# Retention scores moved ahead of the gate's last chunk, forget-gate products moved between the query chunks

## The chip, the cores and the metric

One Trainium2 chip, one core of it. The metric is the device time of one execution in microseconds. The five engines of the core (TensorE for matrix products, VectorE, ScalarE, GpSimd, and SyncE, which only issues transfers here) each run their own list of instructions in order and wait for each other on semaphores.

## The reference

Two blocks of two layers each work on a sequence of 256 tokens with 1024 features, in float32. The first block: an RWKV-7 time mix, a squared-relu MLP, forgetting attention, an MLP. The second block: multi-scale retention, an MLP, MoBA attention, an MLP. The change touches forgetting attention and retention:

```python
def shared_kv(x, kv_norm_g, kv_w, kv_f_bias, k_norm_g):
    h = rmsnorm(x, kv_norm_g)
    proj = h @ kv_w
    k = to_heads(proj[..., :D]); v = to_heads(proj[..., D:2 * D])
    f_logit = proj[..., 2 * D:] + kv_f_bias            # 16 columns, one a head
    k = rmsnorm(k, k_norm_g)
    c = jnp.cumsum(log_sigmoid(f_logit), over time)
# attention: softmax(q k / 8 + c[t] - c[s], causal) v,  q = rmsnorm(heads(h2 @ w_q))

def retention(h, w_in, w_out):          # 4 heads, keys of 256, values of 512
    q, k, v, g = jnp.split(h @ w_in, ...)
    q = retnet_rotary(q, pos); k = retnet_rotary(k, pos) * DK ** -0.5
    scores = (q k) * decay              # causal; the state of earlier chunks is added
    o = scores @ v
    o = o * lax.rsqrt(mean(o * o) + eps)
    return (o * silu(g)) @ w_out
```

## The kernel before, in words

**Large products.** Every weight matrix comes in units of 512 x 512 (1 MB). SyncE loads unit u into one of four raw buffers. ScalarE writes its high half, rounded to the type that TensorE multiplies fast (`hi_unit`, L404), into one of two buffers; VectorE subtracts to get the low half (`lo_unit`, L852). TensorE adds three products: high x high, high x low, low x high (`passes`, L1595). `hi_unit(u)` waits until TensorE has used unit u-2 up. A chunk is 512 output columns: with 1024 input features it takes two units. `chunk` (L1602) computes it into two of the accumulator banks 0 to 3, which alternate from chunk to chunk; it waits until the chunk before last is read out of them, and for the low half of each unit. `mid=(k, f)` calls f ahead of input tile k of 8.

**The order of work** is written out by hand, one list for each engine. `hi_upto(n)` and `lo_upto(n)` do all splits up to unit n-1 that are not done yet; where they stand in the list sets when a split can be done. `U0[name]` is the first unit of a matrix. `read_chunk` (L464, ScalarE) first does the next unit's high half, then waits for the end of the chunk and reads its two banks; with `ahead` it does one high half more before the reading.

**Forgetting attention.** TensorE's list (L2040 to L2061) is: fk 0, fk 1 (keys), fq 0, sums of squares of the keys' heads, fq 1, spread of the keys' roots over the features, fv 0, a wait until VectorE has multiplied the keys (`spread_read` 8), sums of the queries' heads, the products with the 16 gate columns (L2053, L2054, from `WFH` and `WFL`, the high and low halves of `wf`), one row of norm factors (`spread_row`, L1591), a wait for the gate's logits (`f_z`), spread of the queries' roots, fv 1, a wait for the queries' multiply and for four small transfers (`bias_in`), attention. Sums use bank 4, spreads banks 4 to 7, gate products banks 5 and 6.

VectorE (L1293 to L1339) makes the roots' reciprocals (`head_sums`, L998), the keys and queries times their roots and gains (L1309, L1330: 16 operations each), the gate's logits (L1317 to L1322), and, after ScalarE's exponential and logarithm (L765, L767), the cumulative sum (L1334 to L1337). GpSimd (L1526 to L1533) then puts two rows of ones under the queries and two rows of sums under the keys by four transfers, in this order.

**Retention.** TensorE's list: rq, rk, rv 0 to 3, rg 0 to 3, a wait for the last silu read of the gate (L2077), then for each head scores (L2085, banks 0 to 3, the same banks as the chunks) and values (L2094 to L2096). VectorE multiplies scores by the decay (`decay`, L1372), into two buffers in turn. ScalarE squares the values for the norm (`head_rms`, L792), VectorE finishes a head (`head_norm`, L1382). After two heads TensorE transposes them (`turn`, L1550), ScalarE and VectorE split the result (`turn_hi`, `turn_lo`), and chunk reo starts.

Of the kernel before, what the change touches and what calls it, by code (L numbers as in the profile page):

```python
# [18 lines left out]
F32 = mybir.dt.float32  # L19
F32R = mybir.dt.float32r  # L20
ACT = mybir.ActivationFunctionType
# [145 lines left out]
def build(nc, a, out):  # L167

    with ExitStack() as ctx:
        def sb(name, shape, dt=F32):  # L170
            return ctx.enter_context(nc.sbuf_tensor(name, shape, dt))
# [229 lines left out]
        def _(act):  # L401
# [146 lines left out]
            def head_squares(i, src):  # L548
                act.activation(KKSQ if i == 0 else fSQ, src, ACT.Square).then_inc(sq_ready, 1)
# [207 lines left out]
            act.wait_ge(fox_in, 16 * 3)  # L757
            act.activation(WFH, wf.rearrange("p k n -> p (k n)"), ACT.Copy).then_inc(wf_hi, 1)
# [5 lines left out]
            act.wait_ge(f_abs, 1)  # L764
            act.activation(fl[0:NH, :], fl[0:NH, :], ACT.Exp, scale=-1.0).then_inc(f_abs, 1)  # L765
            act.wait_ge(f_abs, 2)
            act.activation(fl[0:NH, :], fl[0:NH, :], ACT.Ln, bias=1.0).then_inc(f_ln, 1)  # L767
            fetch(ACT.Exp)
            read_chunk("fv", 1, by_token(fV))
# [19 lines left out]
            for n in range(4):  # L789
                read_chunk("rg", n, by_token(rG, ACT.Silu), True)  # L790

# [50 lines left out]
        def _(dve):  # L842
# [453 lines left out]
            stats("kv")  # L1296
            lo_upto(U0["fq"] + 4)
            head_sums(1, 1.0 / HD, 0.0)
            lo_upto(U0["fv"] + 2)
            dve.wait_ge(wf_hi, 1)  # L1300
            dve.tensor_tensor(WFL, wf.rearrange("p k n -> p (k n)"), WFH.bitcast(F32), ALU.subtract).then_inc(wf_lo, 1)
            dve.wait_ge(zeroed, 1)
            for b in range(4):
# [11 lines left out]
            dve.wait_ge(f_prod, 1)  # L1315
            dve.wait_ge(fox_in, 16 * 3)
            step(dve.tensor_copy(fc[0:NH, :], psum[5][0:NH, T:2 * T]))  # L1317
            step(dve.tensor_tensor(fz[0:NH, :], psum[5][0:NH, 0:T], fc[0:NH, :], ALU.add))
            step(dve.tensor_tensor(fz[0:NH, :], psum[6][0:NH, 0:T], fz[0:NH, :], ALU.mult))
            dve.tensor_scalar(fz[0:NH, :], fz[0:NH, :], fbias[0:NH, :], None, ALU.add).then_inc(f_z, 1)  # L1320
            dve.wait_ge(f_z, 1)
            dve.scalar_tensor_tensor(fl[0:NH, :], fz[0:NH, :], -1.0, fz[0:NH, :], ALU.mult, ALU.max)\  # L1322
                .then_inc(f_abs, 1)
            for b in range(4):
# [7 lines left out]
                ins.then_inc(spread_read, 1)  # L1332
            dve.wait_ge(f_ln, 1)
            step(dve.scalar_tensor_tensor(fz[0:NH, :], fz[0:NH, :], 0.0, fl[0:NH, :], ALU.min, ALU.subtract))  # L1334
            step(dve.memset(fl, 1.0))
            step(dve.tensor_tensor_scan(fc[0:NH, :], fl[0:NH, :], fz[0:NH, :], 0.0, ALU.mult, ALU.add))
            dve.tensor_scalar(negc[0:NH, :], fc[0:NH, :], -8.0, None, ALU.mult).then_inc(negc_ready, 1)  # L1337
            lo_upto(U0["fo"] + 1)
# [14 lines left out]
            for i, (name, dst) in enumerate((("rq", rQ), ("rk", rK))):  # L1353
                for n in range(2):
# [4 lines left out]
                    for j in range(2):  # L1359
# [8 lines left out]
                        if j == 0:  # L1368
                            lo_upto(ue + 2)
            lo_upto(U0["reo"])  # L1370

            def decay(h):  # L1372

                dve.wait_ge(scores, h + 1)
                if h >= 2:
                    dve.wait_ge(ret_prod, 2 * (h - 1))
                d = rDEC[:, h]
                dve.tensor_tensor(rPT[:, h % 2, 0:T], psum[h][:, 0:T], d, ALU.mult)
                dve.tensor_tensor(rPT[:, h % 2, T:T + P], psum[h][:, T:T + P], d[:, 0:P], ALU.mult)\
                    .then_inc(decayed, 1)  # L1380

# [85 lines left out]
        def _(pool):  # L1467
# [56 lines left out]
            pool.dma_start(SPREAD.rearrange("p k f -> p (k f)"), a["head_spread"]).then_inc(spread_in, 16)  # L1524
            pool.memset(fKP, 0.0).then_inc(zeroed, 1)
            pool.wait_ge(spread_read, 12)  # L1526
            for f in range(2):
                pool.dma_start(fQ2[f][HD * (1 - f):HD * (1 - f) + 1].rearrange("p k t -> p (k t)"), a["ones_row"])\
                    .then_inc(bias_in, 16)
            pool.wait_ge(negc_ready, 1)  # L1530
            for f in range(2):
                pool.dma_start(fKP[HD * (1 - f):HD * (1 - f) + 1, f:NH:2, :], negc[8 * f:8 * f + 8, :])\
                    .then_inc(bias_in, 16)  # L1533
# [15 lines left out]
        def _(pe):  # L1549
# [492 lines left out]
            chunk("fq", 0, "feature", 1, ready=lambda b: pe.wait_ge(turned_lo, SPLIT0[TI["fo"]]))  # L2042
            head_sums(1, fSQ)
            chunk("fq", 1, "feature", 1)
            head_spread(1, frn)
            chunk("fv", 0, "token")
            pe.wait_ge(spread_read, 8)
            head_sums(2, fSQ)
# [6 lines left out]
            spread_row(norm_rstd, 6, 0, NH).then_inc(f_prod, 1)  # L2055
            pe.wait_ge(f_z, 1)
            head_spread(2, frn)
            chunk("fv", 1, "token")
# [13 lines left out]
            for n in range(2):  # L2072
                chunk("rk", n, "feature")
            for name in ("rv", "rg"):
                for n in range(4):
                    chunk(name, n, "token")
            pe.wait_ge(acc_read["act"], READ_COUNT[CHUNK0["rg"] + 3][1])  # L2077
            pe.wait_ge(rotated, 2 * RET_H)

            def ret_scores(h):  # L2080
                for m in range(MT):

                    o = psum[h][:, 0:T] if m == 0 else psum[h][:, T:T + P]
                    for e in range(2):
                        ins = pe.matmul(o, rK[:, h, e, m * P:(m + 1) * P], rQ[:, h, e, m * P:T],  # L2085
                                        start=(m == 0 and e == 0), stop=(m == 1 and e == 1))
                ins.then_inc(scores, 1)

            def ret_values(h):

                pe.wait_ge(decayed, h + 1)
                v = rV[:, :, h * RET_DV:(h + 1) * RET_DV]
                pt, b = rPT[:, h % 2], RET_BANK[h]
# [5 lines left out]
            ret_scores(0)  # L2099
            for h in range(3):  # L2100
                ret_scores(h + 1)
                ret_values(h)
            ret_values(3)
            pe.wait_ge(ret_out, 4)
# [117 lines left out]
```

## Time and profile before

| | |
|---|---|
| median of 3 runs | 1507.8 us (1505.28 to 1509.13) |
| the profiled execution | 1507.7 us, of which 1505.9 from the first to the last instruction (the span) |
| mean granted TensorE clock | 0.98 of full speed |
| busy: TensorE | 1425.2 us, 95% of the span |
| busy: VectorE, ScalarE, GpSimd | 938.6, 701.6, 69.0 us |

The profile is of one execution. Times in its rows count from the first instruction. PE is TensorE, DVE VectorE, ACT ScalarE, POOL GpSimd. L1309 is line 1309 of the kernel; an instruction of a helper has the helper's line. Matrix products are pipelined, so that rows that follow each other overlap a little.

### The profile page before, as it was taken

How to read it: one execution, taken by the hardware profiler on the slowest of the kernel's cores; microseconds unless marked ns; L12 is line 12 of the kernel's file. 1: busy time of each engine (PE TensorE's matmuls, PEld its weight loads, DVE VectorE, ACT ScalarE, POOL GpSimd, SP SyncE). 2: the span in 40 equal slices, each digit the busy share in tenths (PEclk: the TensorE clock that was granted, in tenths of full speed). 3: DMA queues.
4: the chain of work that ended last, by engine and by line, in shares of the span. 5: the costliest groups of instructions: out<-in, count | busy, mean ns of one | idle time of the engine just before them, and what ended most of it. 6: DMA issues, size and time to landing. Idle time of an engine off the chain costs nothing.

```text
span 1505.9 us, 22246 instructions
## 1 busy us (share of the span) xinstructions
PE 1425.2 (95%) x9462; PEld 1222.1 (81%) x9462; DVE 938.6 (62%) x1286; ACT 701.6 (47%) x992; POOL 69.0 (5%) x62
## 2 busy tenths in 40 slices
PE   5997989799999989999999999999999999899998
PEld 5777888688888968788889987778888897678887
DVE  6667674566566586665667643656665667575565
ACT  4463232255445546554444345445454535454443
POOL 0004151100001000000000000000000000000000
PEclk9999999899999999999999999999999999999999
DMA  8320000455556431455566554255555544245552
GB/s 301 116 98 2 30 3 1 171 186 185 189 192 217 169 113 57 140 196 188 186 210 211 180 193 167 104 173 171 196 195 190 183 168 140 91 162 190 187 186 81
DMA packets 34660, 230.28 MB, mean 153 GB/s; under 512 B 4048, under 2 KB 4880, under 8 KB 7936
## 3 DMA queue, kind: packets, MB, share of 16 engines
q1 hardware_dynamic: 32752, 223.29, 43.0%
q0 software_dynamic: 1808, 5.56, 1.2%
q8 instruction: 75, 1.23, 0.3%
q14 instruction: 25, 0.20, 0.0%
HBM read 227.77 MB, written 1.05 MB: 152 GB/s over the span
## 4 chain that ended last, share of the span: by engine, by line
PE 84%; DVE 9%; ACT 4%; issue 2%; DMA 0%; SPq 0%; DVEq 0%; ACTq 0%
PE bank L1598 17%; PE bank L1599 16%; PE bank L1600 16%; PE bank L1674 15%; PE bank L1677 8%; DVE wlo L854 3%; ACT whi L408 2%; PE bank L1882 2%; PE bank L1560 1%; PE bank L1899 1%; DVE arena L1176 1%; ACT arena L566 1%; DVE arena L1309 1%; PE bank L1974 0%; PE bank L1822 0%
## 5 line engine op out<-in xcount | busy, mean ns | idle before, releaser
L854 DVE TENSOR_TENSOR wlo<-raw,whi 128x2048 fp32r<-128x2048 f32 x208 | 477.1, 2295 | 388.9 <-ACT whi L408 388.7
L408 ACT ACTIVATE whi<-raw 128x2048 fp32r<-128x2048 f32 x208 | 398.6, 1916 | 412.1 <-PE bank L1600 278.1
L1598 PE MATMUL bank<-whi,XHL 128*128 128x512 f32 x896 | 353.2, 394 | 8.9 <-DVE XHL L901 6.8
L1599 PE MATMUL bank<-wlo,XHL 128*128 128x512 f32 x896 | 350.7, 391 | 0.0
L1600 PE MATMUL bank<-whi,XHL 128*128 128x512 f32 x896 | 350.5, 391 | 0.0
L1674 PE MATMUL bank<-XHL,whi 128*128 128x512 f32 x1024 | 323.1, 397 | 2.2 <-DVE arena L929 2.2
L1677 PEld LDWEIGHTS bank<-XHL,wlo 128*128 128x128 f32 x1024 | 192.9, 188 | 45.2
L1598 PEld LDWEIGHTS bank<-whi,XHL 128*128 128x128 f32 x896 | 169.3, 189 | 47.2 <-issue 7.2
L1677 PE MATMUL bank<-XHL,wlo 128*128 128x256 f32 x1024 | 201.6, 278 | 0.0
L1600 PEld LDWEIGHTS bank<-whi,XHL 128*128 128x128 f32 x896 | 169.3, 189 | 35.8
L1599 PEld LDWEIGHTS bank<-wlo,XHL 128*128 128x128 f32 x896 | 169.4, 189 | 33.4
L1674 PEld LDWEIGHTS bank<-XHL,whi 128*128 128x128 f32 x1024 | 158.4, 189 | 5.3 <-DVE arena L929 3.0
L1598 PE MATMUL bank<-XHL,whi 128*128 128x256 f32 x512 | 147.8, 289 | 5.9 <-DVE XHL L1070 4.9
L1599 PE MATMUL bank<-XHL,whi 128*128 128x256 f32 x512 | 146.4, 286 | 0.0
L1600 PE MATMUL bank<-XHL,wlo 128*128 128x256 f32 x512 | 146.2, 286 | 0.0
L1598 PEld LDWEIGHTS bank<-XHL,whi 128*128 128x128 f32 x512 | 99.7, 195 | 8.3 <-issue 6.6
L1599 PEld LDWEIGHTS bank<-XHL,whi 128*128 128x128 f32 x512 | 99.9, 195 | 0.1
L1600 PEld LDWEIGHTS bank<-XHL,wlo 128*128 128x128 f32 x512 | 99.7, 195 | 0.0
L498 ACT ACTIVATE arena<-bank 128x256 f32<-128x256 f32 x128 | 47.8, 374 | 49.6 <-PE bank L1677 49.6
L503 ACT ACTIVATE XHL<-arena 128x256 fp32r<-128x256 f32 x128 | 46.0, 409 | 53.2 <-DVE arena L932 53.2
L932 DVE SCALAR_TENSOR_TENSOR arena<-arena 128x256 f32<-128x256 f32 x128 | 54.5, 425 | 4.4
L929 DVE TENSOR_TENSOR arena<-bank,arena 128x256 f32<-128x256 f32 x128 | 53.5, 418 | 0.0
(276 smaller groups left out, 1225.3 us busy)
## 6 DMA issues: line engine op xcount, KB each, us to landing
raw<-in_w_mlp SPq DMA_DIRECT2D x128, 1024.0 KB, 4.9
raw<-in_w_rv SPq DMA_DIRECT2D x8, 1024.0 KB, 5.0
raw<-in_w_rg SPq DMA_DIRECT2D x8, 1024.0 KB, 4.7
raw<-in_w_reo SPq DMA_DIRECT2D x8, 1024.0 KB, 4.8
raw<-in_w_k SPq DMA_DIRECT2D x4, 1024.0 KB, 12.0
raw<-in_w_v SPq DMA_DIRECT2D x4, 1024.0 KB, 5.2
raw<-in_w_r SPq DMA_DIRECT2D x4, 1024.0 KB, 4.8
raw<-in_w_rwo SPq DMA_DIRECT2D x4, 1024.0 KB, 4.8
```

Source lines behind the costliest of these rows:

```text
L408: act.activation(whi[:, u % SPLIT_RING], raw[:, u % RAW_RING], ACT.Copy).then_inc(hi_done, 1)
L498: act.activation(UPL[:, t % 4], psum[up_bank(t)][:, T:2 * T], ACT.Copy).then_inc(up_low, 1)
L503: act.activation(XH[:, KT + t % 8], HID[:, t % 4], ACT.Copy).then_inc(h_hi, 1)
L854: dve.tensor_tensor(wlo[:, u % SPLIT_RING], raw[:, u % RAW_RING], whi[:, u % SPLIT_RING].bitcast(F32), ALU.subtract).then_inc(lo_done, 1)
L929: dve.tensor_tensor(UPZ[:, t % 2], psum[up_bank(t)][:, 0:T], UPL[:, t % 4], ALU.add)\
L932: dve.scalar_tensor_tensor(HID[:, t % 4], UPZ[:, t % 2], 0.0, UPZ[:, t % 2], ALU.max, ALU.mult)\
L1598: pe.matmul(out_, xh[xs], wh[ws], start=start, stop=False)
L1599: pe.matmul(out_, xh[xs], wl[ws], start=False, stop=False)
L1600: return pe.matmul(out_, xl[xs], wh[ws], start=False, stop=stop_)
L1674: pe.matmul(bank[:, :], whi[:, u % SPLIT_RING, k2 + e, cols], XHL[:, kt + e].rearrange("p h t -> p (h t)"), start=(kt + e == 0), stop=False)
L1677: ins = pe.matmul(bank[:, 0:T], wlo[:, u % SPLIT_RING, k2 + e, cols], XH[:, kt + e], start=False, stop=(kt + e == KT - 1))
L1882: ins = pe.matmul(psum[bank][rows, p * HD:(p + 1) * HD], w[rows, f, p], x[rows, f, p], start=(p == 0), stop=(p == KT - 1))
```

## The change

Retention, TensorE: the scores of all heads stand between rg 2 and rg 3, in banks 4 to 7; the values of all heads behind rg 3. VectorE: `decay` writes four buffers in place of two, head 0 ahead of the split of unit rg+7, heads 1 to 3 behind it, and the splits of reo's first two units behind those. ScalarE reads rg 3 without the extra high half ahead.

Forgetting attention, TensorE: gate products and spread row stand between fq 0 and the keys' sums; the queries' sums stand in the middle of fv 0. VectorE: `WFL` and the logits stand behind the split of unit fq+3, ahead of the keys' root; the cumulative sum ahead of the keys' multiply; the queries' root behind it. ScalarE: exponential and logarithm stand ahead of the reading of fq 1, and it loads the table of the square root once more. GpSimd: the sums' transfers stand ahead of those of the ones. `WFH` and `WFL` get room of their own.

```diff
@@ memory
+        WFH, WFL = (sb(n, [P, KT * NH], F32R)[:, :] for n in ("wf_high", "wf_low"))
-        WFH, WFL = (XHL[:, KT, i, 0:KT * NH] for i in range(2))
-        rPT = at(19456, 2, 384)
+        rPT = [at(o, 384) for o in (19456, 19840, 17408, 17792)]
@@ ScalarE
             head_squares(1, fK)
+            act.wait_ge(fox_in, 16 * 3)
+            act.activation(WFH, wf.rearrange("p k n -> p (k n)"), ACT.Copy).then_inc(wf_hi, 1)
             read_chunk("fq", 0, by_feature(fQ))
             hi_upto(U0["fq"] + 4)
             head_roots(1)
+            act.wait_ge(f_abs, 1)
+            act.activation(fl[0:NH, :], fl[0:NH, :], ACT.Exp, scale=-1.0).then_inc(f_abs, 1)
+            act.wait_ge(f_abs, 2)
+            act.activation(fl[0:NH, :], fl[0:NH, :], ACT.Ln, bias=1.0).then_inc(f_ln, 1)
+            fetch(ACT.Sqrt)
             read_chunk("fq", 1, by_feature(fQ))
             act.wait_ge(acc_read["act"], READ_COUNT[CHUNK0["fq"] + 1][1])
             hi_upto(U0["fv"] + 2)
             act.wait_ge(sums_ready, 2)
             head_squares(2, fQ)
-            (the high half WFH stood here)
+            hi_upto(U0["fv"] + 3)
+            head_roots(2)
+            fetch(ACT.Exp)
             act.wait_ge(rstd_done, NORM0[TI["kv"]] + 1)
             read_chunk("fv", 0, by_token(fV))
             hi_upto(U0["fv"] + 4)
-            head_roots(2)
-            (exponential, logarithm and fetch(ACT.Exp) stood here)
             read_chunk("fv", 1, by_token(fV))
...
-                read_chunk("rg", n, by_token(rG, ACT.Silu), True)
+                read_chunk("rg", n, by_token(rG, ACT.Silu), n < 3)
@@ VectorE
             lo_upto(U0["fq"] + 4)
+            dve.wait_ge(wf_hi, 1)
+            dve.tensor_tensor(WFL, wf.rearrange("p k n -> p (k n)"), WFH.bitcast(F32), ALU.subtract).then_inc(wf_lo, 1)
+            dve.wait_ge(f_prod, 1)
+            (the five operations L1317 to L1322, to f_z and f_abs)
             head_sums(1, 1.0 / HD, 0.0)
             lo_upto(U0["fv"] + 2)
-            (WFL stood here)
+            dve.wait_ge(f_ln, 1)
+            (the four operations L1334 to L1337, to negc_ready)
             (the keys' multiply, L1309)
-            lo_upto(U0["fv"] + 4)
             head_sums(2, 1.0 / HD, 0.0)
-            (L1317 to L1322 stood here)
+            lo_upto(U0["fv"] + 3)
             for b in range(4):
                 (the queries' multiply, L1330)
+                if b == 0:
+                    lo_upto(U0["fv"] + 4)
-            (L1334 to L1337 stood here)
             lo_upto(U0["fo"] + 1)
...
-            lo_upto(U0["reo"])
+            lo_upto(U0["rg"] + 7)
             def decay(h):
                 dve.wait_ge(scores, h + 1)
                 if h >= 2:
-                    dve.wait_ge(ret_prod, 2 * (h - 1))
+                    dve.wait_ge(rotated, 2 * RET_H)
+                (two multiplies, now from psum[4 + h] into rPT[h])
             decay(0)
+            lo_upto(U0["reo"])
+            for h in range(1, RET_H):
+                decay(h)
+            lo_upto(U0["reo"] + 2)
             for h in range(3):
-                decay(h + 1)
-                if h == 0:
-                    lo_upto(U0["reo"] + 2)
                 head_norm(h)
@@ GpSimd: the two transfers of negc (behind zeroed and negc_ready) now stand ahead of
@@ the wait for spread_read 12 and the two transfers of ones_row
@@ TensorE
             chunk("fq", 0, "feature", 1, ready=lambda b: pe.wait_ge(turned_lo, SPLIT0[TI["fo"]]))
+            pe.wait_ge(fox_in, 16 * 3)
+            pe.wait_ge(wf_lo, 1)
+            (the 16 gate products, L2053 and L2054)
+            pe.wait_ge(rstd_done, NORM0[TI["kv"]] + 1)
+            spread_row(norm_rstd, 6, 0, NH).then_inc(f_prod, 1)
             head_sums(1, fSQ)
             chunk("fq", 1, "feature", 1)
+            pe.wait_ge(f_z, 1)
             head_spread(1, frn)
-            chunk("fv", 0, "token")
+            def query_sums():
+                pe.wait_ge(spread_read, 5)
+                head_sums(2, fSQ)
+            chunk("fv", 0, "token", mid=(4, query_sums))
             pe.wait_ge(spread_read, 8)
-            (head_sums(2), the gate products, the spread row and the wait for f_z stood here)
             head_spread(2, frn)
             chunk("fv", 1, "token")
...
-            (rg 3, a wait for its reading, then scores and values in turn stood here)
+            for n in range(3):
+                chunk("rg", n, "token")
+            pe.wait_ge(rotated, 2 * RET_H)
+            for h in range(RET_H):
+                ret_scores(h)                    # into psum[4 + h]
+            chunk("rg", 3, "token")
+            for h in range(RET_H):
+                ret_values(h)      # waits for decayed 2 (h = 0) or 4, and for h >= 2 also for
+                                   # the reading of rg h out of banks 0 to 3
```

## Rows read from the trace of the kernel before

**Rows 1.** The page's chain of waits, shares of the span by engine.
```profile
PE 84%; DVE 9%; ACT 4%; issue 2%; DMA 0%; SPq 0%; DVEq 0%; ACTq 0%
```

**Rows 2.** Timeline, TensorE, forgetting attention: start, us, what [idle before <-ended by].
```profile
517.18 0.36 PE L1598 MATMUL bank<-XHL,whi 128*128 128x256 f32 x1
...
528.87 1.15 PE L1731 MATMUL bank<-arena 32*128 32x256 f32 x16
...
542.50 1.07 PE L1715 MATMUL bank<-arena,c_head_window 128*32 128x256 f32 x16 [1.37 <-DVE arena L1309]
...
543.97 0.47 PE L2053 MATMUL bank<-XHL 128*16 128x512 f32 x1
...
546.92 0.61 PE L1591 MATMUL bank<-c_ident,small 128*16 128x128 f32 x4
551.25 1.15 PE L1731 MATMUL bank<-arena 32*128 32x256 f32 x16 [3.72 <-DVE arena L1320]
...
564.96 2.39 PE L1745 MATMUL bank<-arena 128*128 128x128 f32 x12
```

**Rows 3.** Windows: stretch, us, busy of five engines, PEclk, DMA, GB/s.
```profile
120.00:130.00 10.00, 4.13 (x144) 4.02 (x146) 7.33 (x6) 1.19 (x2) 0.70 (x1) 0.66 0.01 2
550.00:560.00 10.00, 8.74 (x43) 6.96 (x44) 8.86 (x20) 3.82 (x6) 0.00 (x0) 0.83 0.14 57
935.00:945.00 10.00, 6.47 (x28) 4.42 (x27) 2.87 (x5) 5.24 (x7) 0.00 (x0) 1.00 0.00 1
```

**Rows 4.** Timeline, TensorE, retention.
```profile
939.83 2.88 PE L2085 MATMUL bank<-arena 128*128 128x256 f32 x16 [3.52 <-ACT arena L484]
...
955.57 1.91 PE L1560 MATMUL bank<-c_ident,arena 128*128 128x128 f32 x16
957.67 0.47 PE L1598 MATMUL bank<-whi,XHL 128*128 128x512 f32 x1 [0.19 <-DVE XHL L901]
```

**Rows 5.** Timeline, ScalarE, retention.
```profile
938.53 1.25 ACT L484 ACTIVATE arena<-bank,small 128x512 f32<-128x512 f32 x2
939.79 1.28 ACT L444 ACT_TABLE_LOAD   x1
```

**Rows 6.** Timeline, ScalarE, behind chunk fq 0.
```profile
515.83 1.08 ACT L477 ACTIVATE arena<-bank 128x512 f32<-128x512 f32 x2 [3.78 <-PE bank L1600]
516.79 1.92 ACT L408 ACTIVATE whi<-raw 128x2048 fp32r<-128x2048 f32 x1
```

**Rows 7.** Timeline, VectorE, forgetting attention.
```profile
518.74 2.29 DVE L854 TENSOR_TENSOR wlo<-raw,whi 128x2048 fp32r<-128x2048 f32 x1 [4.37 <-ACT whi L408]
...
521.85 1.75 DVE L1005 RECIPROCAL arena<-arena 128x256 f32<-128x256 f32 x1 [0.48 <-ACT arena L555]
...
534.25 0.28 DVE L1301 TENSOR_TENSOR XHL<-arena,XHL 128x128 fp32r<-128x128 f32 x1
534.46 8.00 DVE L1309 SCALAR_TENSOR_TENSOR arena<-bank,vecs,arena 64x256 f32<-64x256 f32 x16
542.48 4.49 DVE L854 TENSOR_TENSOR wlo<-raw,whi 128x2048 fp32r<-128x2048 f32 x2
...
560.35 0.40 DVE L1334 SCALAR_TENSOR_TENSOR arena<-arena 16x256 f32<-16x256 f32 x1
...
561.88 0.28 DVE L1337 TENSOR_SCALAR arena<-arena 16x256 f32<-16x256 f32 x1
```

**Rows 8.** Timeline, VectorE, retention.
```profile
947.69 0.16 DVE L1386 TENSOR_SCALAR ret_sums<-ret_sums 128x2 f32<-128x2 f32 x1
...
948.32 1.41 DVE L1393 SCALAR_TENSOR_TENSOR arena<-bank,ret_sums,arena 128x512 f32<-128x512 f32 x2
...
956.84 1.29 DVE L901 TENSOR_TENSOR XHL<-bank,XHL 128x512 fp32r<-128x512 f32 x2 [0.87 <-ACT XHL L456]
```

**Rows 9.** Timeline, GpSimd, forgetting attention.
```profile
560.71 0.99 POOL L1528 DMA_DIRECT2D arena<-in_ones_row  x2 [90.37 <-DVE arena L1330]
```

**Rows 10.** Transfers of 540 to 575: issues, KB each, us to landing.
```profile
arena<-in_ones_row POOLq DMA_DIRECT2D x2, 8.0 KB, 1.8
```

More of the change, by code:

```diff
@@ L761, in _ @@
             hi_upto(U0["fv"] + 4)
-            head_roots(2)
[L764 to L768, printed above, removed]
             read_chunk("fv", 1, by_token(fV))
@@ L1297, in _ @@
             lo_upto(U0["fq"] + 4)
+            dve.wait_ge(wf_hi, 1)
+            dve.tensor_tensor(WFL, wf.rearrange("p k n -> p (k n)"), WFH.bitcast(F32), ALU.subtract).then_inc(wf_lo, 1)
+            dve.wait_ge(f_prod, 1)
+            dve.wait_ge(fox_in, 16 * 3)
+            step(dve.tensor_copy(fc[0:NH, :], psum[5][0:NH, T:2 * T]))
+            step(dve.tensor_tensor(fz[0:NH, :], psum[5][0:NH, 0:T], fc[0:NH, :], ALU.add))
+            step(dve.tensor_tensor(fz[0:NH, :], psum[6][0:NH, 0:T], fz[0:NH, :], ALU.mult))
+            dve.tensor_scalar(fz[0:NH, :], fz[0:NH, :], fbias[0:NH, :], None, ALU.add).then_inc(f_z, 1)
+            dve.wait_ge(f_z, 1)
+            dve.scalar_tensor_tensor(fl[0:NH, :], fz[0:NH, :], -1.0, fz[0:NH, :], ALU.mult, ALU.max)\
+                .then_inc(f_abs, 1)
             head_sums(1, 1.0 / HD, 0.0)
             lo_upto(U0["fv"] + 2)
-            dve.wait_ge(wf_hi, 1)
-            dve.tensor_tensor(WFL, wf.rearrange("p k n -> p (k n)"), WFH.bitcast(F32), ALU.subtract).then_inc(wf_lo, 1)
+            dve.wait_ge(f_ln, 1)
+            step(dve.scalar_tensor_tensor(fz[0:NH, :], fz[0:NH, :], 0.0, fl[0:NH, :], ALU.min, ALU.subtract))
+            step(dve.memset(fl, 1.0))
+            step(dve.tensor_tensor_scan(fc[0:NH, :], fl[0:NH, :], fz[0:NH, :], 0.0, ALU.mult, ALU.add))
+            dve.tensor_scalar(negc[0:NH, :], fc[0:NH, :], -8.0, None, ALU.mult).then_inc(negc_ready, 1)
             dve.wait_ge(zeroed, 1)
@@ L1375, in decay @@
                 if h >= 2:
-                    dve.wait_ge(ret_prod, 2 * (h - 1))
[L1377 to L1380, printed above, removed]
+                    dve.wait_ge(rotated, 2 * RET_H)
+                d, s = rDEC[:, h], psum[4 + h]
+                dve.tensor_tensor(rPT[h][:, 0:T], s[:, 0:T], d, ALU.mult)
+                dve.tensor_tensor(rPT[h][:, T:T + P], s[:, T:T + P], d[:, 0:P], ALU.mult).then_inc(decayed, 1)
             def head_norm(h):
@@ L1525, in _ @@
             pool.memset(fKP, 0.0).then_inc(zeroed, 1)
+            pool.wait_ge(zeroed, 1)
+            pool.wait_ge(negc_ready, 1)
+            for f in range(2):
+                pool.dma_start(fKP[HD * (1 - f):HD * (1 - f) + 1, f:NH:2, :], negc[8 * f:8 * f + 8, :])\
+                    .then_inc(bias_in, 16)
             pool.wait_ge(spread_read, 12)
@@ L1528, in _ @@
                 pool.dma_start(fQ2[f][HD * (1 - f):HD * (1 - f) + 1].rearrange("p k t -> p (k t)"), a["ones_row"])\
[L1529 to L1532, printed above, removed]
                     .then_inc(bias_in, 16)
@@ L2054, in _ @@
                 pe.matmul(psum[5][0:NH, 0:T], WFL[:, cols], XH[:, k], start=False, stop=(k == KT - 1))
+            pe.wait_ge(rstd_done, NORM0[TI["kv"]] + 1)
             spread_row(norm_rstd, 6, 0, NH).then_inc(f_prod, 1)
+            head_sums(1, fSQ)
+            chunk("fq", 1, "feature", 1)
             pe.wait_ge(f_z, 1)
+            head_spread(1, frn)
+            def query_sums():
+                pe.wait_ge(spread_read, 5)
+                head_sums(2, fSQ)
+            chunk("fv", 0, "token", mid=(4, query_sums))
+            pe.wait_ge(spread_read, 8)
             head_spread(2, frn)
@@ L2073, in _ @@
                 chunk("rk", n, "feature")
[L2074 to L2078, printed above, removed]
+            for n in range(4):
+                chunk("rv", n, "token")
+            for n in range(3):
+                chunk("rg", n, "token")
             def ret_scores(h):
                 for m in range(MT):
-                    o = psum[h][:, 0:T] if m == 0 else psum[h][:, T:T + P]
+                    o = psum[4 + h][:, 0:T] if m == 0 else psum[4 + h][:, T:T + P]
                     for e in range(2):
@@ L2089, in ret_values @@
             def ret_values(h):
-                pe.wait_ge(decayed, h + 1)
+                pe.wait_ge(decayed, 2 if h == 0 else 4)
+                if h >= 2:
+                    pe.wait_ge(acc_read["act"], READ_COUNT[CHUNK0["rg"] + h][1])
                 v = rV[:, :, h * RET_DV:(h + 1) * RET_DV]
-                pt, b = rPT[:, h % 2], RET_BANK[h]
+                pt, b = rPT[h], RET_BANK[h]
                 pe.matmul(psum[b][:, :], pt[:, 0:P], v[:, 0], start=True, stop=True).then_inc(ret_prod, 1)
@@ L2097, in ret_values @@
                     .then_inc(ret_prod, 1)
-            ret_scores(0)
-            for h in range(3):
-                ret_scores(h + 1)
+            pe.wait_ge(rotated, 2 * RET_H)
[3 more added lines that the diff above has]
+            for h in range(RET_H):
                 ret_values(h)
-            ret_values(3)
             pe.wait_ge(ret_out, 4)
```

21 lines of the change are left out of this document (removed).

## Prediction

> **What bounds the kernel now.** I read the chain of waits first: 84% of the span hangs on TensorE [rows 1]. So only two things can move the time: TensorE's own work, which this change merely reorders, and the stretches in which TensorE stands still or runs at its lower clock. The timeline of TensorE in the two stages that the change touches shows these stretches.
>
> In the forget attention's stage there are two. After the first value chunk TensorE waits 1.37 us for the keys' last multiply; then come the query sums (from 542.50), the forget-gate products (543.97) and their spread row (546.92), and after these it waits 3.72 us for the gate's small VectorE operations [rows 2]. In 550 to 560 the granted clock is 0.83 [rows 3]: a third of those 10 us ran at the lower of the two levels (1.2 instead of 2.4 GHz), which on the second value chunk costs half of 3.4, 1.7 us. Together 6.8 us can be had here. In the retention stage TensorE waits 3.52 us for the gate's last silu read, then does scores and values [rows 4]. The whole of it, 10.3 us or 0.7% of the time, is the most that the change can be after. For what the reordering puts in their place I read ScalarE's, VectorE's and GpSimd's timelines of the same stretch.
>
> **Retention: scores ahead of rg3.** Between 939.83 and 955.57 lie four heads of scores and of values [rows 4]; two heads of scores take 2.88, so four take about 5.5 (without a second start-up) and the values about 10.2. The scores move before chunk rg 3: their operands are ready (rotations of rk, long before), their new banks 4 to 7 are idle. rg 3, which ended at 939.83 - 3.52 = 936.3, now ends at 941.8; decay (two VectorE multiplies a head) and the split of unit rg+7 (2.29 [rows 7]) lie beside rg 3, in a chunk about as long as fv 1's 11.1. At 941.8 the values start at once, in banks that no silu read holds; they end at 952.0. TensorE's idle 3.52 is gone.
>
> What is late next is the norm chain. rg 3 loses its read-ahead, so ScalarE does in order: two silu reads from 941.95 (1.25), a table load (1.28 [rows 5]) and its fetch (some 0.2, like the small operations of [rows 8]), the high half of unit reo+1 (1.92 [rows 6]), to 946.6. VectorE has that unit's low half (2.29 [rows 7]) in front of the first head's norm: 948.95. One head of norm takes VectorE 2.04 now (the 0.16 us operation at 947.69, root, reciprocal and two multiplies of 1.41 in all, to 949.73 [rows 8]). Two heads end at 953.0, and the first transposes wait for two: TensorE idles 1.0 us. The third head's multiplies end at 955.0, and only then VectorE takes the first turned bank's low half (0.65, half of the 1.29 [rows 8]): chunk reo starts at 955.7, instead of 957.67 [rows 4]. Gain 2.0 us. Bounds: 3.5 us if the norms keep up, 0 if each head of norm also waits out ScalarE's squares. I take 2.0, as every term has a row.
>
> **Forget gate between the query chunks.** The moved products need WFL, the low half of the gate's weights. VectorE makes it after `lo_upto(U0["fq"] + 4)`, so behind the split of unit fq+3. That split cannot be early: its high half waits for a buffer that the end of chunk fq 0 frees, and on ScalarE it stands behind the two reads of that chunk. In the trace: fq 0 ends, the reads start at 515.83, the high half at 516.79 [rows 6], the low half runs 518.74 to 521.0 [rows 7]. WFL (0.28) is there at 521.3. Today the query chunk's second unit needs that split only 5.8 us after 517.18, so nobody notices. In the changed program TensorE's queue has, right behind fq 0, the wait for WFL; key sums and chunk fq 1 stand behind it. TensorE idles from 515.8 to 521.3: **5.5 us new**.
>
> From there, on the clock of the rows: gate products and spread row 3.56 (543.97 to 547.53 [rows 2]) end at 524.9; key sums 1.46 at 526.3; fq 1 takes 11.7 (517.18 to 528.87) to 538.0; key spread 1.1: first value chunk from 539.1. The gate's small operations, exponential, logarithm and one table load more (1.28 [rows 5]) lie under fq 1's 11.7: nothing. Without that cover they cost their 3.72 as now.
>
> - ScalarE reads fq 1 (1.08) and splits fv+1 (1.92): 541.1; VectorE's half 2.29: 543.4. Now the cumulative sum stands ahead of the keys: 560.35 to 562.1 [rows 7], 1.75: 545.1. The first quarter of the keys' 8.00 us: 547.1.
> - TensorE reaches the middle of the value chunk at 539.1 + 5.4 = 544.5, and there are the query sums, which need that first quarter (bank 4). It **waits 2.6**. Sums 1.46, second half 5.4: 554.1.
> - Keys end at 553.1; the query root takes 0.8 to the reciprocal (521.03 to 521.85) and its 1.75 [rows 7]: 555.7. TensorE **waits 1.6** for the query spread, which takes 1.15 [rows 2]: 556.9. VectorE splits fv+2 only now, to 558.0: TensorE **waits 1.1**. The second value chunk at full clock takes 11.1: 569.1.
> - VectorE: first quarter of the queries 2.0, split of fv+3 2.29, the rest 6.0: 568.2. GpSimd issues the row of ones 0.3 later (560.71, after queries that ran their 8.0 from 552.4), the second 0.5 behind it, 1.8 to landing [rows 9, 10]: 570.8. The attention **waits 1.7** for it. The gate's rows go ahead of that on GpSimd and are long there.
>
> The attention starts at 570.8 instead of 564.96 [rows 2]: +5.8 us. The old 6.8 are gone, and 12.5 of waits are there. From 538 on this is VectorE's chain, so a slow clock there would be hidden; before 538 it is TensorE's own.
>
> **The clock after the new stall.** Of idles of that size in dense work the rows show two kinds: in 935 to 945 TensorE idled 3.52 and kept 1.00; in 120 to 130 it idled 5.87 (busy 4.13) and got 0.66, so 6.8 us at the lower level, of which at least 0.9 and at most 4.1 fell on work, a price of 0.5 to 2.1 us [rows 3]. The new idle of 5.5 is nearest to the second, and the drop at 550 cost 1.7: I take 1.7, bounds 0 and 2.9 (all of the 5.8 that the products, sums and first matmuls take).
>
> The Trainium skill says (TensorE: Matmul & The Clock Gate, Part 1, "What's actually happening") that the clock is gated by default and activity releases it, by a monitor that runs free of the kernel's start. By that rule, the two kinds of idle differ by chance of position, and the term is 0 or about 1.7, nothing sure: it moves chances, not the sum.
>
> **Sum.** -2.0 + 5.8 + 1.7 = +5.5 us. The profiled execution took 1507.7 us (span 1505.9), the median of the runs is 1507.8, so no correction: **1513.3 us**. A measurement can tell about 0.3%, 4.5 us, from no change.
>
> **Rivals.**
> - *The clock holds.* Mechanism as above without the drop, and the norm chain anywhere between its bounds: +5.8 - 2.0 = +3.8, with the full 3.5 +2.3: 1510 to 1511.6. For it: the idle at 936 kept its clock. Against: the new one is 2 us longer.
> - *The stall does not hold the queue* (not slower). If TensorE started key sums and fq 1 past the waiting products, the 5.5 us and the drop would be covered: +0.3 - 2.0 = -1.7, 1506.1. It decides from the point where less than some 1.7 of the 5.5 stays. Against: at 547.5 to 551.25 TensorE stood for the gate [rows 2] with both splits of the next chunk done by 546.97 [rows 7]. The Trainium skill says the same (same page, Part 2, "Step-by-step: what each phase is for"): only weight loads are pulled ahead, matmuls stay in order. By that rule this rival has no room; it keeps a small chance for a misread order.
> - *A second drop.* The waits of 2.6, 1.6 and 1.1 follow closely; a drop that lasts into the attention, whose products are not covered, or in the retention's two new short idles costs 1.7 more, and the first could reach 2.9: +5.8 + 2.9 + 1.7 - 1.0 = +9.4, 1517.2.
> - *The retention gives nothing*: the norm chain at its slow bound puts back all of its 2.0, 1515.3. It is inside the forecast's range and has no chance of its own.
>
> Even if every wait after the stall vanished, TensorE's own work from 515.8 to the attention is 5.5 + 3.56 + 1.46 + 11.7 + 1.1 + 10.9 + 1.46 + 1.15 + 11.1 = 47.9, against 49.2 now: 1.3 us gained, with 3.5 of the retention 4.8. So faster by over 0.3% is nearly excluded.
>
> **Numbers.** Forecast 0.47, clock holds 0.33, second drop 0.15, no stall 0.05. Slower by over 0.3%: the forecast and the second drop, 0.62 and a little of the first rival, less what of the forecast falls short: 0.62. Same 0.35, faster 0.03. The likeliest's own range is 1511.8 to 1515.3; the range 1508.5 to 1518 leaves out the no-stall case and what lies beyond the second drop.
>
> **What would show it.** In the profile of the changed kernel: TensorE's gate products with about 5.5 us of idle before them, ended by VectorE's low half of the gate's weights; a granted clock under 1.00 in the 10 us behind it; about 2.6 us before the query sums, ended by the keys' multiply; short waits before the query spread, the second value chunk and the attention; no idle before the values of retention, but some 1 us before the turn of reo. I am wrong if the gate products follow fq 0 at once, or if chunk reo starts later against the end of rg 2 than now.

## The result, and the profile of the changed kernel

The changed kernel takes 1512.07 us (median of 16 runs, 1510.52 to 1515.21), the kernel before beside it on the same chip 1507.99 us (16 runs, 1505.28 to 1513.5). The ratio is 1.0028, with a 95% interval of 1.0018 to 1.0037: 4.1 us slower, between 2.7 and 5.6. Its profiled execution took 1511.1 us with a span of 1509.3, that is 3.4 us more than the span before.

First the changed kernel's chain of waits, shares of the span by engine. It hangs on TensorE as before (84% in [rows 1], 83% here), so that the difference is to be sought in what TensorE waits for and in its clock.

```profile
PE 83%; DVE 10%; ACT 5%; issue 2%; DMA 0%; SPq 0%; DVEq 0%; POOL 0%; ACTq 0%
```

TensorE's timeline of the forgetting attention, after, answers to [rows 2]:

```profile
519.42 0.59 PE L2052 MATMUL bank<-XHL,wf_high 128*16 128x512 f32 x1 [5.59 <-DVE wf_low L1300]
...
538.41 1.15 PE L1736 MATMUL bank<-arena 32*128 32x256 f32 x16
...
547.62 1.07 PE L1720 MATMUL bank<-arena,c_head_window 128*32 128x256 f32 x16 [2.38 <-issue]
...
556.34 1.15 PE L1736 MATMUL bank<-arena 32*128 32x256 f32 x16
...
558.53 0.47 PE L1603 MATMUL bank<-whi,XHL 128*128 128x512 f32 x1 [1.04 <-DVE wlo L855]
...
571.35 2.46 PE L1750 MATMUL bank<-arena 128*128 128x128 f32 x12 [1.67 <-DMA arena<-in_ones_row]
```

The reader is to see five things. The gate products have 5.59 us of idle ahead of them, and it ends with VectorE's low half of the gate's weights. The query sums wait 2.38; the profile names no releaser, but this is the wait for the first quarter of the keys' multiply, which ends on VectorE at 547.55 by the rows below. Between 547.62 and 556.34 lie the sums and the second half of the value chunk; the spread of the queries' roots follows without a wait. Then come 1.04 for the split of unit fv+2 and 1.67 for the row of ones before the attention starts.

VectorE's timeline shows where the 5.59 come from. It answers to [rows 7]:

```profile
516.78 2.29 DVE L855 TENSOR_TENSOR wlo<-raw,whi 128x2048 fp32r<-128x2048 f32 x1 [4.37 <-ACT whi L408]
518.99 0.28 DVE L1300 TENSOR_TENSOR wf_low<-arena,wf_high 128x128 fp32r<-128x128 f32 x1
...
541.58 2.29 DVE L855 TENSOR_TENSOR wlo<-raw,whi 128x2048 fp32r<-128x2048 f32 x1 [4.05 <-ACT whi L408]
543.79 0.41 DVE L1314 SCALAR_TENSOR_TENSOR arena<-arena 16x256 f32<-16x256 f32 x1
...
545.55 8.00 DVE L1326 SCALAR_TENSOR_TENSOR arena<-bank,vecs,arena 64x256 f32<-64x256 f32 x16
```

The 0.28 us that make the low half stand behind a split of 2.29, and that split waited 4.37 us for ScalarE's high half, which cannot start before fq 0 has ended. Further down, the split of unit fv+1, the cumulative sum (543.79 to 545.55) and the keys (8.00, a quarter is 2.0, so 547.55) stand one behind the other.

The windows (stretch, us, busy of five engines, PEclk, DMA, GB/s) answer to [rows 3]. A clock of 1.00 is the higher of TensorE's two levels (2.4 GHz), 0.50 would be the lower (1.2 GHz) for the whole stretch. The clock fell during the stall and stayed low over the products. It fell a second time behind the wait of the query sums: in 540 to 560 it is again below 1.00, as it was in 550 to 560 before, though there it followed the old wait of 3.72 us.

```profile
510.00:520.00 10.00, 4.41 (x34) 3.91 (x34) 4.79 (x3) 2.96 (x4) 0.00 (x0) 0.92 0.47 177
520.00:530.00 10.00, 10.00 (x67) 6.57 (x65) 3.87 (x7) 1.96 (x3) 0.00 (x0) 0.74 0.31 105
...
540.00:550.00 10.00, 7.62 (x45) 5.74 (x45) 8.08 (x14) 5.27 (x3) 1.02 (x2) 0.95 0.48 179
550.00:560.00 10.00, 8.96 (x46) 6.76 (x46) 9.29 (x15) 4.97 (x6) 0.00 (x0) 0.88 0.08 12
```

TensorE in the retention, after, answers to [rows 4]. Scores (931.72, 5.16 to the start of rg 3), rg 3 (936.88) and values (947.87) follow each other without idle; the turn waits 0.61 and chunk reo 0.68.

```profile
931.72 5.40 PE L2094 MATMUL bank<-arena 128*128 128x256 f32 x32
...
936.88 0.48 PE L1603 MATMUL bank<-whi,XHL 128*128 128x512 f32 x1
...
947.87 1.02 PE L2105 MATMUL bank<-arena 128*128 128x512 f32 x2
...
958.95 1.96 PE L1565 MATMUL bank<-c_ident,arena 128*128 128x128 f32 x16 [0.61 <-DVE arena L1396]
961.59 0.47 PE L1603 MATMUL bank<-whi,XHL 128*128 128x512 f32 x1 [0.68 <-DVE XHL L902]
```

Two rows of the kernel before bound the stages there: the last product of fq 0, which ends at 515.79, and the first of rg 3.

```profile
515.51 0.28 PE L1600 MATMUL bank<-XHL,wlo 128*128 128x256 f32 x1
...
925.26 0.39 PE L1598 MATMUL bank<-whi,XHL 128*128 128x512 f32 x1
```

By stage, in the two profiled executions: from the end of fq 0 to the attention 49.17 us (515.79 to 564.96) became 57.52 (513.83 to 571.35), +8.35. From the attention to the end of rg 2, 360.30 became 360.37. From there to chunk reo, 32.41 (925.26 to 957.67) became 29.87 (931.72 to 961.59), -2.54. Together +5.9. Ahead of fq 0's end this execution was 1.96 us quicker, and behind reo 0.5, in work that the change does not touch; hence +3.4 in the spans. Over all ten profiles of this document the end of fq 0 lies between 512.2 and 518.6 us, with the same products ahead of it. So spans of single executions are not compared below, but stages.

### The profile page after: what moved, and what is told of

Its sections match the earlier page's. It is cut to its first block, busy times and chain, and to the rows that moved or that the text cites. A ratio compares the mean times of both kernels' runs of the same rounds, so it can differ in the third digit from the quotient of the medians.

```text
span 1509.3 us, 22251 instructions
## 1 busy us (share of the span) xinstructions
PE 1424.8 (94%) x9462; PEld 1219.6 (81%) x9462; DVE 938.4 (62%) x1286; ACT 702.4 (47%) x994; POOL 69.0 (5%) x62
## 4 chain that ended last, share of the span: by engine, by line
PE 83%; DVE 10%; ACT 5%; issue 2%; DMA 0%; SPq 0%; DVEq 0%; POOL 0%; ACTq 0%
PE bank L1603 16%; PE bank L1605 16%; PE bank L1604 16%; PE bank L1679 15%; PE bank L1682 7%; DVE wlo L855 3%; ACT whi L408 2%; PE bank L1887 2%; PE bank L1565 1%; DVE arena L1177 1%; PE bank L1904 1%; ACT arena L566 1%; DVE arena L1337 1%; DVE arena L1326 1%; DVE arena L1180 0%
## 5 line engine op out<-in xcount | busy, mean ns | idle before, releaser
L1604 PEld LDWEIGHTS bank<-wlo,XHL 128*128 128x128 f32 x896 | 169.1, 189 | 33.3
```

What stands on the lines that cost most here:

```text
L1604: pe.matmul(out_, xh[xs], wl[ws], start=False, stop=False)
```

## Experiments

The theory: the new stall ahead of the gate products and the clock that it costs make the loss, the retention gives 2 to 2.5 us back. The rivals: the loss comes from the waits of VectorE's later chain; the clock would have been lower anyway; the retention gives nothing in the median.

**The halves alone: ret_only and fox_only.** Each is the kernel before with the hunks of one layer; the diff shows a part of them. Every time below stands beside the kernel before, run again with it.

```diff
 # ret_only: the kernel before, with
+            for h in range(RET_H):
+                ret_scores(h)
+            chunk("rg", 3, "token")
...
+                read_chunk("rg", n, by_token(rG, ACT.Silu), n < 3)
 # fox_only: the kernel before, with
+            pe.wait_ge(wf_lo, 1)
+            (the 16 gate products, behind fq 0)
...
+            chunk("fv", 0, "token", mid=(4, query_sums))
```

> Only the retention half of the change. Theory (the norm chain is what is late next): TensorE's 3.5 us before the values are gone, some 1.3 us of new short waits before and behind the transposes stay, so from the start of rg 3 to the start of reo it takes about 29.9 instead of 32.4 us: -2.5, near 1505.5 us. Rival 1 (norms keep up): -3.5, 1504.5, with no wait before the transposes. Rival 2 (given back): no change, 1508.

> Only the forget-attention half. Theory: the stall before the gate products (5.6), the slow clock on them (2.0) and four waits on VectorE's chain stand against 6.8 us removed, +6.6 (so that both halves add up to the measured +4.1) to +8.3 (as the two profiles have it from the end of fq 0 to the attention): 1514.6 to 1516.3. Rival (the loss is in the retention or elsewhere, and this half is neutral): 1508 to 1510.

ret_only takes 1502.83 us (10 runs) against 1507.5: ratio 0.997 [0.9959, 0.9982], 4.5 us less (2.7 to 6.2). fox_only takes 1516.5 (6 runs): 1.006 [1.0044, 1.0075], 9.0 us more (6.6 to 11.3). The halves add up to 4.5, near the whole's 4.1. The loss of fox_only is a little above the 6.6 to 8.3 expected, and its profiled execution, at 1510.94 us, is the fastest of its six (the others took 1515.7 to 1520.3), so that its profile shows an execution with little of the loss. TensorE in the retention of ret_only:

```profile
925.21 5.40 PE L2084 MATMUL bank<-arena 128*128 128x256 f32 x32
...
952.44 1.97 PE L1560 MATMUL bank<-c_ident,arena 128*128 128x128 f32 x16 [0.61 <-DVE arena L1392]
...
955.09 0.47 PE L1598 MATMUL bank<-whi,XHL 128*128 128x512 f32 x1 [0.68 <-DVE XHL L901]
```

From scores to reo this is 29.88 us, as in the changed kernel, and 2.53 less than before. The rival that the retention gives nothing falls. So does the one in which the norms keep up, for the waits of 0.61 and 0.68 are there. The median gained more than this stage; the last experiment looks for the rest. In fox_only's profile the stall is 5.6 us again, the clock falls again, and behind its retention's old wait it fell a second time:

```profile
510.00:520.00 10.00, 4.41 (x26) 3.02 (x25) 3.30 (x3) 2.88 (x3) 0.00 (x0) 0.72 0.46 151
...
940.00:950.00 10.00, 6.76 (x23) 5.00 (x23) 2.80 (x5) 5.24 (x7) 0.00 (x0) 0.83 0.00 0
```

**The stall taken away: wfl_early.** The low half of the gate's weights ahead of the split of unit fq+3 in place of behind it; all else as in the changed kernel.

```diff
-            lo_upto(U0["fq"] + 4)
+            lo_upto(U0["fq"] + 3)
             dve.wait_ge(wf_hi, 1)
             dve.tensor_tensor(WFL, ...).then_inc(wf_lo, 1)
+            lo_upto(U0["fq"] + 4)
```

> The changed kernel, with the gate weights' low half one split earlier on VectorE (ahead of unit fq+3, whose high half needs fq 0's end). Theory: no idle before the gate products, no drop of the clock on them, everything behind hangs on the end of fq 1, so the attention starts 7.6 us earlier: 1504.5, some 3.5 under the kernel before. Rival 1 (only the stall goes, the slow clock stays with the thin products): 5.6 less, 1506.5. Rival 2 (VectorE's chain is bound by something before fq 1's end and takes the time back): the attention starts at most 3 us earlier, 1509 to 1512.

It takes 1503.83 us (12 runs): 0.9981 [0.997, 0.9991], 2.9 us under the kernel before and, from the ratios, 7 us under the changed one. TensorE, forgetting attention, in it:

```profile
514.23 0.40 PE L2053 MATMUL bank<-XHL,wf_high 128*16 128x512 f32 x1
...
530.68 1.15 PE L1737 MATMUL bank<-arena 32*128 32x256 f32 x16
...
563.61 2.47 PE L1751 MATMUL bank<-arena 128*128 128x128 f32 x12 [1.69 <-DMA arena<-in_ones_row]
```

No idle is left ahead of the products. Behind them nothing changed: from the keys' spread to the attention 32.93 us, in the changed kernel 32.94 (538.41 to 571.35). So VectorE's chain behind takes as long in both, and the stall with its clock is what turned the change from a gain into a loss. Without the stall the forgetting attention's stage takes 49.2 us (from fq 0's end at 514.40), as long as the 49.17 of the kernel before: the moves in this stage gain nothing against that profile even then, and what wfl_early gains is near what the retention half gives.

**The clock alone: fill.** The stall stays, but 22 more products (128 x 512, into bank 7, whose result nothing reads) run in it.

```diff
+            for _ in range(22):
+                pe.matmul(psum[7][:, :], XH[:, KT, 0:P], XHL[:, KT + 1].rearrange(...), start=True, stop=True)
             pe.wait_ge(fox_in, 16 * 3)
             pe.wait_ge(wf_lo, 1)
```

> The changed kernel, with 22 products of 512 columns into a free bank that nobody reads, in the place of TensorE's idle ahead of the gate products. Theory (the idle is what lowers the clock): the stall's length stays, the granted clock stays 1.00 in 510 to 530, the products take 2.95 instead of 5.1, so 2.0 less: 1510.1. Rival (thin products are slow there for another reason, their place or their operands): no change, 1512, with the clock low or the products slow at full clock.

The windows of fill, beside those of the changed kernel above, and its rows from the first gate product to the attention:

```profile
510.00:520.00 10.00, 9.41 (x58) 7.99 (x57) 4.79 (x3) 3.02 (x4) 0.00 (x0) 1.00 0.46 183
520.00:530.00 10.00, 10.00 (x86) 8.21 (x85) 4.07 (x7) 4.41 (x6) 0.00 (x0) 1.00 0.31 107
...
540.00:550.00 10.00, 7.62 (x48) 5.73 (x47) 9.57 (x19) 2.79 (x2) 1.02 (x2) 1.00 0.32 108
550.00:560.00 10.00, 7.43 (x44) 5.66 (x43) 9.38 (x11) 4.86 (x6) 0.00 (x0) 1.00 0.30 104
```

```profile
519.48 0.40 PE L2054 MATMUL bank<-XHL,wf_high 128*16 128x512 f32 x1 [0.59 <-DVE wf_low L1300]
...
535.93 1.15 PE L1736 MATMUL bank<-arena 32*128 32x256 f32 x16
...
545.14 1.07 PE L1720 MATMUL bank<-arena,c_head_window 128*32 128x256 f32 x16 [2.38 <-issue]
...
553.85 1.15 PE L1736 MATMUL bank<-arena 32*128 32x256 f32 x16 [1.53 <-issue]
...
568.90 2.47 PE L1750 MATMUL bank<-arena 128*128 128x128 f32 x12 [1.70 <-DMA arena<-in_ones_row]
```

The products start as late as in the changed kernel (519.48, there 519.42), but the clock stays at 1.00. From the first of them to the keys' spread TensorE needs 16.45 us, as in wfl_early (514.23 to 530.68), and not 18.99 (519.42 to 538.41). The attention starts at 568.90, 2.45 us earlier. The median is 1509.03 (11 runs), 1.0015 [1.0004, 1.0026]; against the changed kernel's 1.0028 that is some 2 us, but the two intervals overlap, so that the times alone do not show it. The clock that falls in the stall is an effect of the idle, by these profiles, and cost 2.5 us in the changed kernel's; over the same work fox_only (517.82 to 535.78) and norm_free (523.59 to 541.72) lost 1.5 and 1.7.

The second drop is missing in fill too, and its place shows: there is a wait of 1.53 us before the queries' spread (553.85), which the changed kernel does not have. From the keys' spread to the attention fill takes 32.97 us, the changed kernel 32.94. So the second drop cost nothing; VectorE's chain covered it.

**VectorE's chain behind: wfl_scan.** wfl_early, with the cumulative sum ahead of the split of unit fv+1 instead of behind it.

```diff
-            lo_upto(U0["fv"] + 2)
+            lo_upto(U0["fv"] + 1)
             (the four operations of the cumulative sum)
+            lo_upto(U0["fv"] + 2)
```

> As wfl_early, and the four operations of the cumulative sum one split earlier on VectorE too, between the splits of fv+0 and fv+1, where VectorE idles some 4 us. Theory (from the end of fq 1 to the attention everything hangs on VectorE's chain): the keys' multiply, the query root, the query multiply and the ones' transfer all come 1.75 us earlier, and so does the attention: 1502.1 beside 1503.8 of wfl_early. Rival (TensorE's own products set the attention's start there): the wait before the query sums shrinks from 2.4 to 0.6, the others grow, no change, 1503.8.

```profile
529.20 1.15 PE L1738 MATMUL bank<-arena 32*128 32x256 f32 x16
...
536.66 1.07 PE L1722 MATMUL bank<-arena,c_head_window 128*32 128x256 f32 x16 [0.63 <-issue]
...
545.38 1.15 PE L1738 MATMUL bank<-arena 32*128 32x256 f32 x16 [1.55 <-issue]
547.57 0.47 PE L1605 MATMUL bank<-whi,XHL 128*128 128x512 f32 x1 [1.04 <-DVE wlo L855]
...
560.39 2.47 PE L1752 MATMUL bank<-arena 128*128 128x128 f32 x12 [1.67 <-DMA arena<-in_ones_row]
```

In the profile the stage from the keys' spread is 31.19 us, 1.74 less than in wfl_early: the cumulative sum's 1.75 stood whole in the chain, and the query sums now wait 0.63. Behind it stand the waits that fill has as well, 1.55, 1.04 and 1.67. The median, 1503.2 (9 runs), 0.9965 [0.9952, 0.9978], is not to be told from wfl_early's: the intervals overlap. So the profile speaks for the chain and against the rival in which the later waits grow, and the total decides nothing.

**The new waits of the retention: norm_free.** The changed kernel, with both halves of the split of unit reo+1 behind the fourth head's norm.

```diff
 # ScalarE
-            hi_upto(U0["reo"] + 2)
...
             head_rms(3)
+            hi_upto(U0["reo"] + 2)
 # VectorE
-            lo_upto(U0["reo"] + 2)
+            lo_upto(U0["reo"] + 1)
...
             head_norm(3)
+            lo_upto(U0["reo"] + 2)
```

> The changed kernel, with both halves of unit reo+1 moved from in front of the norms to behind the fourth head's. Theory (that split holds the norm chain up): the first head's norm starts 2.7 us earlier, the 0.6 us before the transposes go and chunk reo starts 1.3 us earlier: 1510.8. Rival (the split is then late for reo's second unit): the gain is given back there by a wait on its low half, 1512 or more.

```profile
935.10 5.40 PE L2095 MATMUL bank<-arena 128*128 128x256 f32 x32
...
961.55 1.91 PE L1566 MATMUL bank<-c_ident,arena 128*128 128x128 f32 x16
963.66 0.47 PE L1604 MATMUL bank<-whi,XHL 128*128 128x512 f32 x1 [0.19 <-DVE XHL L902]
```

The idle ahead of the turn is gone and that ahead of reo is 0.19, as before the change; scores to reo take 28.56 us, 1.31 less than in the changed kernel. So that split did hold up the norms. It is not late for reo either: from the start of reo to TensorE's next wait both profiles take 47.1 us (963.66 to 1010.73, in the changed kernel 961.59 to 1008.65), so that the gain is not given back there. The total does not show it: 1512.01 (12 runs), 1.0025 [1.0013, 1.0037], where 1510.8 was expected. That was a miss; a gain of 1.3 us is smaller than these intervals, and as a time of the whole kernel this experiment decides nothing. The clock of its stall is no explanation: it had 0.66 in 520 to 530 and 1.00 on either side, that is 6.8 us at the lower level, and the changed kernel's 0.92 and 0.74 in two stretches come to the same.

**All of it together: all_moved.** wfl_early and norm_free, and VectorE's chain of the forgetting attention put in the order in which TensorE needs it.

```diff
 # VectorE
-            lo_upto(U0["fv"] + 2)
             (the cumulative sum)
+            lo_upto(U0["fv"] + 1)
             for b in range(4):
                 (the keys' multiply)
+                if b == 1:
+                    lo_upto(U0["fv"] + 2)
...
-            for b in range(4):
-                (both halves of the queries' multiply, then split of fv+3 behind b == 0)
+            for f in (1, 0):
+                for b in range(4):
+                    (one half of the queries' multiply)
+                    ins.then_inc(odd_read if f else spread_read, 1)
+                    if f and b == 1:
+                        lo_upto(U0["fv"] + 4)
 # GpSimd: the ones' transfers
-            pool.wait_ge(spread_read, 12)
+            pool.wait_ge(odd_read, 4)
 # TensorE
-            chunk("fq", 1, "feature", 1)
-            pe.wait_ge(f_z, 1)
-            head_spread(1, frn)
+            chunk("fq", 1, "feature", 1, mid=(6, key_spread))
```

> wfl_early and norm_free together, and VectorE's chain shortened: cumulative sum ahead of the split of fv+0, key spread on TensorE inside fq 1, two quarters of the keys ahead of the split of fv+1, the queries' odd heads first so that the ones' transfers start under the even ones. Theory (stall, chain and norms are the whole of the loss): the attention starts 5.5 us and chunk reo another 3.8 earlier than in the kernel before: 1498.7 against 1508. Rival (new waits take their place, 1.0 of them known, before fv 1): 1502 to 1504.

```profile
513.91 0.40 PE L2056 MATMUL bank<-XHL,wf_high 128*16 128x512 f32 x1
...
557.45 2.39 PE L1754 MATMUL bank<-arena 128*128 128x128 f32 x12
...
917.73 5.40 PE L2101 MATMUL bank<-arena 128*128 128x256 f32 x32
...
944.18 1.91 PE L1569 MATMUL bank<-c_ident,arena 128*128 128x128 f32 x16
946.29 0.47 PE L1607 MATMUL bank<-whi,XHL 128*128 128x512 f32 x1 [0.19 <-DVE XHL L902]
```

It takes 1496.35 us (6 runs, 1495.12 to 1499.54): 0.992 [0.9902, 0.9937], 12 us or 0.8% under the kernel before, and some 2 us under what was expected. From the gate products to the attention TensorE needs 43.5 us; of the idles between them only 0.4 and 0.7 us for two splits are left, and the clock holds at 1.00. The retention's stage is norm_free's 28.56. The same moves, with the order of VectorE's list put right and the keys' spread moved into fq 1, gain three times what the change as made loses. How much each of these adjustments gives was not taken apart. Against the first profile of the kernel before the two stages give some 9.6 us of the 12 (9.5 to 14.8); the rest is taken up below.

**The kernel before once more: before_again.** No edit, one further profile.

> The kernel before, profiled a second time. Theory (whether the clock falls after the 3.5 us idle ahead of the retention's scores is chance): a granted clock of 1.00 or of about 0.83 in the 10 us behind that idle; 0.83 would say that the retention half saves up to 1.7 us more in part of the executions. Rival (after dense work it always holds): 1.00.

TensorE's windows and rows of the retention in this second profile of the kernel before, to be put beside [rows 3] and [rows 4]:

```profile
940.00:950.00 10.00, 6.47 (x23) 4.79 (x23) 2.77 (x5) 5.24 (x7) 0.00 (x0) 0.83 0.00 1
```

```profile
928.97 0.39 PE L1598 MATMUL bank<-whi,XHL 128*128 128x512 f32 x1
...
943.54 4.27 PE L2085 MATMUL bank<-arena 128*128 128x256 f32 x16 [3.52 <-ACT arena L484]
...
962.77 0.47 PE L1598 MATMUL bank<-whi,XHL 128*128 128x512 f32 x1 [0.19 <-DVE XHL L901]
```

The idle of 3.52 us is the same, but here the clock fell behind it: the first two heads' scores take 4.27 us and not 2.88, and rg 3 to reo take 33.8 us (928.97 to 962.77) where the first profile has 32.41. fox_only, which has the same retention, takes 33.7. The wait that the retention half removes costs up to 1.4 us more in such executions, and that is a part of why ret_only gained more than its stage of 2.53. Three profiles do not say how often this happens, so how much of the 4.5 us it explains is open; the interval of ret_only, from 2.7, leaves little to explain at its lower end.

The same holds for the other stage. From fq 0's end to the attention the old order takes 49.2, 50.0 (before_again) and 50.6 us (ret_only), the new one with its stall 57.5, 56.5 (fox_only) and 56.7 (norm_free), with edits elsewhere and another clock in each. So the +8.35 of the first two profiles is the widest pair that these six allow; the means lie 7.0 apart. With the retention's 33.3 and 29.9 in the mean, the two stages come to +3.5, inside the 2.7 to 5.6 measured. From these means all_moved's two stages gain some 11 us of its 12.

## Why the prediction was right, step by step

The forecast's 1513.3 us stands 1.2 above the 1512.07 measured, and the direction and the two causes were as forecast. The time alone would not have shown this, as the rival in which the clock holds ends at 1511.6; the clock in the profiles does. The prediction gave 0.62 to a loss of over 0.3%; it is 0.28% (0.18 to 0.37), so that this line is not decided.

- *The stall* was sized 5.5 and is 5.59; it ended as said, with the low half of the gate's weights behind the split of unit fq+3. wfl_early removes it by moving this one operation, and with it the loss. The rival in which the stall does not hold the queue falls: key sums and fq 1 stood idle behind it.
- *The clock behind it* was taken at 1.7, within 0 to 2.9. From the first product to the keys' spread it cost 2.5 us in the changed kernel's profile and 1.5 and 1.7 in the two others with this stall, and with fill it is gone. The rival in which the clock holds falls, at least for the three profiles that have this stall: the changed kernel, fox_only and norm_free.
- *VectorE's chain.* Waits of 2.6, 1.6, 1.1 and 1.7 were worked out, and 2.38, 0, 1.04 and 1.67 came. The missing 1.6 was not gained: a second drop of the clock fell on the query sums and the second half of fv 0, which took 8.72 us (547.62 to 556.34) instead of 1.46 + 5.4, and used the wait up. In fill and wfl_scan, where the clock held, the wait is there with 1.53 and 1.55. That a slow clock is hidden there was said; that there would be one was not. From the end of fq 1 to the attention, 32.94 us against 32.8 forecast. In the whole stage 8.35 came in this profile where 5.8 + 1.7 = 7.5 were forecast.
- *The retention's own stage* was taken at -2.0 and came out at -2.54. The mechanism was right, norm_free shows it: the split of unit reo+1 stands in front of the norms. The size was off, since the idles are 0.61 and 0.68 where 1.0 was forecast for the first alone, and the scores of four heads took 5.16 and not 5.5.
- *What was not thought of*: the old idle of 3.52 us had kept its clock in the one profile that there was, and the prediction read this as what it does. In two of the three profiles that have this wait the clock fell behind it. So the kernel before paid, in some executions, for a drop that the change removes, and the retention half is worth 4.5 us (2.7 to 6.2) in the medians. For the same reason its bound of 10.3 us on what can be had may be too low: all_moved gained 12 (9.5 to 14.8). That 4.1 us were lost and not the 5.8 of the two stages fits this, as the means of the stages come to 3.5, but three profiles of each are few and the rest stays open.
- *Where the sum was lucky*: against the two first profiles the clock was sized 0.8 too low and the retention 0.5 too small a gain, and these two misses point in opposite directions.

The rival of a second drop, 1517.2, got its drop, but in a place where VectorE's chain covered it, as fill shows.

## What to carry to other kernels

Before a product is moved forward in TensorE's list, follow its smallest operand back through the lists of the other engines: 0.28 us of VectorE work that stood behind one split held the whole queue for 5.6 us, and the same 0.28 us one place earlier cost nothing. A wait that is moved ahead of independent work is dearer than the same wait behind it, for everything in the queue waits along and the clock may fall. And where a split stands between two steps of a short chain (cumulative sum, multiply, norm), count it as part of the chain: moving the split of reo+1 behind the last norm took 1.31 us out of its stage, moving that of fv+1 behind the cumulative sum 1.74, in the profiles; the medians of these two runs are too coarse to show it. Last, price an idle from more than one profile: the same stage of the same order differed by 1.4 us from execution to execution.

## What the runs showed of the hardware

TensorE's clock fell in all three profiles with 5.6 us of idle in dense work (the changed kernel, fox_only, norm_free), in each for some 6.8 us at the lower level, and it did not when products filled the idle but for 0.59 us.

Behind an idle of 3.5 us it fell in before_again (3.52 us of idle, 0.83 in 940 to 950) and in fox_only (3.24 us, 0.83 in the same stretch), and stayed at 1.00 in the first profile of the kernel before (3.52 us): the same program, the same idle, two outcomes, so that one profile does not say what such an idle costs.

Behind the old gate wait of 3.7 us it fell in all three profiles that have it (before, before_again, ret_only; 0.83, 0.83 and 0.68 in 550 to 560).

A shorter idle was not safe either. Behind the 2.4 us before the query sums the clock fell in four profiles (the changed kernel, fox_only, norm_free, wfl_early; 0.83 in one 10 us stretch of the last three) and held in fill, which has the same wait. It fell there after TensorE had gone back to work: in the changed kernel the products resume at 547.62, and their start-to-start distance grows from 0.23 to 0.43 us only from about 549.
